# A decoder block on eight cores: the normalised input transposed by DMA on the sync queue, with new order tables

### Which function is being tuned?

```
h = rms_norm(x, pre_norm_g)                       # x: 8 x 4096 x 1024 float32
proj = h @ w_in                                   # 1024 -> 6656
rnn_x, rnn_gate, q, k, v, attn_gate, merge_logits = split(proj)
c = causal_depthwise_conv(rnn_x, conv_w, conv_b)  # width 4
y_rnn = rg_lru(c, ...)                            # block-diagonal gates, linear recurrence over time
br_rnn = (y_rnn * silu(rnn_gate)) @ w_rnn_out
y_attn = sliding_window_sink_attention(q, k, v)   # window 128, 16 query heads, 4 kv heads, ALiBi, sinks
br_attn = (y_attn * silu(attn_gate)) @ w_attn_out
g_rnn, g_attn = split(sigmoid(merge_logits + b_gate))
out = (g_rnn * br_rnn + g_attn * br_attn) @ w_out
return x + rms_norm(out, post_norm_g)
```

### What was edited?

The transposes move from PE and ACT to the DMA engines. SP, at the word `Ft` of PE's table, waits for `h` and issues one DMA transpose of 128 x 1024 bf16 from `hb` into `hT` (semaphores `ht0` to `ht3`, one for each tile of a chunk). The PE step `Ft`, its eight matmuls and its bank, and the ACT copy are gone. PE's K0 waits for `ht0` to `ht3`, and `Fq` on ACT waits on `ht...` where it waited for PE. All order tables are written anew; only their starts are shown.

```diff
-    if ph in ("RX", "RG", "K", "Q", "V", "AG", "T", "PV", "YT", "O", "Ft"):
+    if ph in ("RX", "RG", "K", "Q", "V", "AG", "T", "PV", "YT", "O"):
@@ sync
+            def transpose_h(ch, tt):
+                N = ch * 4 + tt
+                e.wait_ge(S["h"], N + 1)
+                if ch:
+                    e.wait_ge(S["ht%d" % tt], 16 * ch)
+                if ch >= 2 and tt == 0:
+                    e.wait_ge(S["tiles"], ring["ml", ch - 2, 15][0] + 1)
+                e.dma_start_transpose(out=hT[ch % 2][:, :, tt * 128:(tt + 1) * 128], in_=hb[N % 2][:]).then_inc(S["ht%d" % tt], 16)
...
+                elif ph == "Ft":
+                    transpose_h(ch, i)
@@ tensor
             def K(ch, i):
                 if i == 0:
                     for tt in range(4):
-                        wait_read(e, ("Ft", ch, tt))
+                        e.wait_ge(S["ht%d" % tt], 16 * (ch + 1))
...
-            def Ft(ch, tt):
...
-                for d in range(8):
-                    ins = e.transpose(bb[:, d * 128:(d + 1) * 128], hb[N % 2][:, d * 128:(d + 1) * 128], ident[:])
-                ins.then_inc(S["tiles"], 1)
@@ scalar
                     if N >= 2:
-                        wait_tile(e, ("Ft", (N - 2) // 4, (N - 2) % 4))
+                        e.wait_ge(S["ht%d" % ((N - 2) % 4)], 16 * ((N - 2) // 4 + 1))
...
-                elif ph == "Ft":
...
-                    e.activation(out=hT[ch % 2][:, :, i * 128:(i + 1) * 128],
-                                 in_=bank(("Ft", ch, i))[:].bitcast(BF16).rearrange("p (d t) -> p d t", d=8),
-                                 func=AF.Identity).then_inc(freed(("Ft", ch, i)), 1)
@@ FIRST_TENSOR
-    Ft0 LX0 LX1 Ft1 LX2 LD0 Ft2 Ft3 LX3 K0 RX0 LX0+ Q0 Q1 RX1 S0 RG0 Q2 Q3 T0 K1 S1 LX1+ GA0 RG1 RX2 S2 V0 V1 S3 S4 Q4 T1 LX2+ GA1
+    LX0 LX1 LD0 Ft0 LX2 Ft1 LX3 LX0+ K0 Ft2 Ft3 RG0 Q0 Q1 RX0 Q2 Q3 S0 RX1 RX2 LX1+ RG1 K1 GA0 T0 S1 S2 S3 V0 T1 T2 RX3 T3 Ft0+ S4
@@ FIRST_SCALAR
-    Fq0 Ft0 Fq1 C0 Fq2 C1 Fq3 Ft1 C2 C3 Ft2 Ft3 C4 K0 RX0 Q0 Fq0+ Q1 RX1 C5 RG0 S0 CB0 Q2 Q3 GA0 C6 RG1 S1 K1 CB1 C7 RX2 C8 S2 C9 V0
+    Fq0 C0 C1 Fq1 C2 Fq2 Fq3 Fq0+ RG0 C3 Q0 C4 C5 RX0 K0 Q1 Q2 Q3 S0 C6 C7 RX1 K1 CB0 C8 RX2 GA0 RG1 S1 S2 S3 V0 RX3 C9 C10 CB1 C11
```

More of the change, by code:

```diff
@@ new lines @@
+    V1 AG0 Q4 LX2+ PV0 AG1 GA1 S5 ML0 PV1 AG2 T4 T5 S6 Q5 AG3 RX4 S7 Q6 Ft1+ YT0 YT1 PV2 S8 T6 T7 GA2 Q7 RX5 S9 LX3+ YT2 RG2 ML1
+    LX0++ Ft2+ RG3 Ft3+ GA3 S10 RX6 RX7 AG4 PV3 T8 T9 S11 K0+ T10 PV4 S12 AG5 AG6 RG4 S13 GA4 LX1++ AG7 GA5 YT3 S14 T11 Q0+ Q1+ K1+
+    PV5 RG5 S15 T12 Q2+ Q3+ RX0+ RX1+ AG0+ AG1+ T13 T14 GA6 GA7 S0+ T15 YT4 YT5 PV6 PV7 RG6 AG2+ V0+ S1+ YT6 AG3+ S2+ RG7 V1+ RX2+
+    RX3+ Q4+ S3+ Q5+ RG0+ RG1+ GA0+ YT7 GA1+ S4+ T0+ MO0 S5+ MO1 T1+ T2+ ML2 Q6+ ML3 T3+ PV0+ RX4+ S6+ Q7+ PV1+ MO2 MO3 GA2+ RX5+
@@ L69 @@
+    YT0+ T4+ T5+ S7+ ML4 ML5 S8+ PV2+ MO4 MO5 GA3+ AG4+ S9+ T6+ T7+ RG2+ AG5+ AG6+ PV3+ YT1+ AG7+ S10+ LX2++ RX6+ YT2+ ML6 GA4+
+    S11+ RX7+ T8+ RG3+ T9+ LX3++ Ft0++ Ft1++ ML7 PV4+ S12+ GA5+ RG4+ RG5+ MO6 MO7 LD1 S13+ LR0 YT3+ YT4+ Ft2++ Ft3++ ML0+ T10+ S14+
+    LR1 O0 GA6+ T11+ LX0+++ O1 O2 O3 GA7+ LR2 O4 S15+ O5 PV5+ T12+ O6
 """.split()
 TENSOR = """
-    T13- O7-- RG6- PV6- K0 Q0 Q1 RX0 T14- K1 S0 Q2 T15- RX1 YT5- LX1+ Q3 PV7- RG7- S1 ML1- V0 YT6- S2 T0 GA0 ST0-- AG0 YT7- S3 T1 Q4
-    AG1 RX2 Q5 V1 S4 T2 LR3-- AG2 T3 MO0- ST1-- GA1 S5 AG3 PV0 RX3 RG0 ML2- RG1 MO1- T4 Q6 LX2+ MO2- PV1 RX4 S6 LR0- ML3- T5 RG2 GA2
@@ L74 @@
-    YT0 S7 RX5 T6 Q7 MO3- S8 GA3 PV2 RG3 ST2-- ML4- S9 LX3+ MO4- ML5- YT1 ML6- ST3-- LR1- T7 MO5- GA4 S10 T8 RX6 PV3 ML7- S11 RX7
-    AG4 RG4 RG5 T9 Ft0+ S12 AG5 GA5 PV4 MO6- T10 YT2 S13 AG6 YT3 LR2- Ft1+ AG7 YT4 MO7- ML0 GA6 O0- Ft2+ GA7 LX0++ S14 O1- O2- T11
-    Ft3+ O3- PV5 O4- T12 O5- S15 O6-
+    K0 O7-- RG6- Q0 T13- Q1 K1 PV6- RX0 RX1 ST0-- S0 Q2 T14- T15- YT5- Q3 PV7- RG7- ML1- S1 Q4 V0 S2 GA0 T0 ST1-- Q5 AG0 YT6- AG1
+    AG2 LX1+ RX2 GA1 V1 YT7- S3 T1 AG3 T2 S4 RG0 MO0- T3 PV0 LR3-- RX3 PV1 MO1- S5 LX2+ ML2- S6 RG1 ML3- Q6 MO2- GA2 S7 Q7 RX4 T4
@@ L77 @@
+    T5 RG2 YT0 RG3 S8 MO3- LR0- RX5 PV2 GA3 ML4- S9 T6 LX3+ T7 MO4- ML5- YT1 ML6- MO5- S10 GA4 ML7- S11 T8 T9 PV3 RX6 YT2 Ft0+ S12
+    RX7 Ft1+ GA5 RG4 RG5 AG4 PV4 AG5 MO6- AG6 T10 AG7 YT3 MO7- ST2-- LR1- S13 ML0 YT4 GA6 Ft2+ GA7 S14 Ft3+ ST3-- T11 O0- O1- O2-
+    O3- LR2- PV5 T12 O4- S15 O5- O6- LX0++
 """.split()
 LAST_TENSOR = """
-    K0 O7-- RG6- Q0 Q1 T13- ST0-- RX0 T14- RX1 S0 ST1-- K1 PV6- Q2 T15- Q3 YT5- RG7- V0 PV7- S1 ML1- S2 Q4 YT6- V1 Q5 YT7- T0 AG0
-    GA0 S3 T1 AG1 RX2 AG2 S4 GA1 T2 PV0 MO0- AG3 S5 Q6 MO1- RX3 T3 S6 ML2- LR3-- RG0 Q7 PV1 T4 S7 MO2- S8 ST2-- ML3- RG1 T5 ML4- T6
@@ L82 @@
[L82 to L85, removed]
+    RG6- O7-- K0 Q0 Q1 K1 RX0 RX1 T13- T14- ST0-- Q2 T15- PV6- ST1-- ST2-- YT5- RG7- PV7- S0 Q3 Q4 S1 ML1- S2 YT6- V0 Q5 AG0 S3 T0
@@ new lines @@
+    AG1 AG2 YT7- GA0 V1 T1 S4 LR3-- RX2 RX3 GA1 AG3 S5 MO0- PV0 T2 MO1- ML2- S6 T3 ML3- PV1 T4 Q6 S7 MO2- MO3- Q7 RG0 T5 T6 S8 RG1
+    ML4- MO4- LR0- S9 T7 YT0 RX4 RG2 RG3 PV2 RX5 GA2 GA3 S10 PV3 YT1 ML5- MO5- RX6 T8 T9 S11 ML6- LR1- LR2- YT2 AG4 RX7 RG4 GA4 AG5
+    S12 MO6- GA5 ML7- PV4 YT3 T10 T11 ST3-- MO7- S13 AG6 AG7 S14 RG5 S15 PV5 T12 GA6 RG6 RG7 O0- YT4 O1- O2- YT5 T13 T14 O3- GA7
+    PV6 LR3- ML0 ST0- T15 LR0 O4- PV7 O5- O6- O7- YT6 YT7 ML1 ML2 MO0 MO1 MO2 MO3 ML3 MO4 ML4 ST1- ML5 MO5 ML6 ST2- ML7 MO6 MO7 O0
@@ L93 @@
[L93 to L96, removed]
@@ L100 @@
 SCALAR = """
[L101 to L104, removed]
+    CB0 S1 Q4 V0 GA0 CB1 S2 YT6- AG0 Fq0+ Q5 AG1 AG2 RX2 YT7- GA1 V1 RG0 AG3 S3 RS0 S4 RX3 S5 S6 ML2- Fq1+ RG1 ML3- CB2 CB3 Q6 Q7
@@ L112 @@
+    O2 O3 O4 O5 O6 O7
 """.split()
 FIRST_VECTOR = """
[L115 to L118, removed]
```

90 lines of the change are left out of this document (42 added, 48 removed).

### Where does the old version spend its time?

How to read it: one execution, slowest core, us unless ns; L and a number is a source line. 1 busy time by engine, 2 the same in 40 slices (tenths; PEclk the granted TensorE clock), 3 DMA queues, 4 the chain that set the end, 5 groups by cost and what they waited for, 6 DMA issues and landing times.

```text
span 1364.5 us, 33875 instructions; the slowest of 8 cores (1345.7 to 1364.5 us)
## 1 busy us (share of the span) xinstructions
PE 1256.0 (92%) x8704; PEld 702.1 (51%) x8704; DVE 1072.6 (79%) x2646; ACT 890.4 (65%) x2122; POOL 452.4 (33%) x615
## 2 busy tenths in 40 slices
PE   1978889888999999999999999999999999998997
PEld 1434444436544565446554565446554565444644
DVE  3668898888768986898788987798778978789824
ACT  4668768677646775668666686668666686556512
POOL 1224234342234331444233341353223432333213
PEclk9989999998999999999999999999999999999999
DMA  9987449875555433573454453573365444352473
GB/s 261 260 271 263 171 124 312 276 239 192 188 186 178 159 129 140 177 253 129 149 200 163 155 186 134 177 248 140 114 214 185 156 171 155 132 206 96 142 263 139
DMA packets 69593, 253.51 MB, mean 186 GB/s; under 512 B 7840, under 2 KB 7968, under 8 KB 69408
## 3 DMA queue, kind: packets, MB, share of 16 engines
...
## 4 chain that ended last, share of the span: by engine, by line
PE 77%; DMA 7%; issue 6%; DVE 5%; ACT 3%; POOL 1%; SPq 1%; DVEq 0%; ACTq 0%; POOLq 0%
PE bk L424 50%; PE bk L547 8%; PE bk L433 7%; PE sbk L485 3%; DMA wring<-scr 3%; PE bk L495 2%; DMA xres<-wP 2%; PE bk L458 2%; PE bk L511 2%; DMA xt<-x 1%; PE bk L469 1%; PE bk L521 1%; PE bk L471 1%; PE bk L559 1%; DMA scr<-wring 1%
## 5 line engine op out<-in xcount | busy, mean ns | idle before, releaser
L424 PE MATMUL bk<-hT,wring 128*128 128x512 bf16 x2688 | 625.1, 384 | 27.3 <-DVE TG L789 9.3
L424 PEld LDWEIGHTS bk<-hT,wring 128*128 128x128 bf16 x2688 | 254.9, 99 | 322.9 <-issue 56.2
L699 ACT ACTIVATE probs<-SC,nm 128x129 bf16<-128x129 f32 x512 | 198.9, 398 | 24.0 <-PE bk L424 13.5
L769 DVE SCALAR_TENSOR_TENSOR cacc<-xr,pv,cacc 128x512 f32<-128x512 f32 x192 | 166.4, 867 | 36.8 <-POOL xr L935 15.7
L952 POOL TENSOR_TENSOR e<-At 128x512 f32<-128x512 f32 x64 | 70.3, 1099 | 290.8 <-ACT At L650 290.7
L715 ACT ACTIVATE Mt<-bk,dc 128x512 f32<-128x512 f32 x128 | 83.8, 686 | 103.9 <-PE bk L424 90.6
L836 DVE CUSTOM_DVE_ANT_0 SC<-sbk,dmask_sb,dc 128x128 f32<-128x128 f32 x512 | 149.4, 348 | 0.7 <-DVE sbk L832 0.2
L433 PE MATMUL bk<-wring,hT 128*128 128x256 bf16 x1024 | 125.4, 277 | 5.5 <-ACT At L644 5.5
L547 PE MATMUL bk<-wring,mrg 128*128 128x256 bf16 x1024 | 120.7, 274 | 6.7 <-POOL mrg L972 5.3
L424 PE MATMUL bk<-ygr,wring 128*128 128x512 bf16 x512 | 121.0, 379 | 3.1 <-DMA wring<-scr 2.3
L972 POOL TENSOR_TENSOR mrg<-Mt 128x512 bf16<-128x512 f32 x64 | 86.0, 1345 | 108.0 <-DVE Mt L877 107.6
...
## 6 DMA issues: line engine op xcount, KB each, us to landing
wring<-scr SPq DMA_DIRECT2D x266, 512.0 KB, 5.6
xres<-wP SPq DMA_DIRECT2D x50, 512.0 KB, 10.6
scr<-wring POOLq DMA_DIRECT2D x38, 512.0 KB, 8.9
xt<-x SPq DMA_DIRECT2D x32, 512.0 KB, 5.9
xres<-x SPq DMA_DIRECT2D x32, 512.0 KB, 6.4
out<-xres SPq DMA_DIRECT2D x32, 512.0 KB, 7.9
stgx<-wP SPq DMA_DIRECT2D x26, 512.0 KB, 9.7
gpre<-gbc SPq DMA_DIRECT2D x1, 512.0 KB, 7.2
```

What stands on the lines that cost most here:

```text
L424: ins = e.matmul(bank(key)[:], lhsT=ws[:, d, j * 128:(j + 1) * 128], rhs=rhs[:, d, :], start=(d == 0), stop=(d == 7))
L699: e.activation(out=P(H)[:, k, 0:129], in_=SC[s][:, k, :], func=AF.Exp, scale=-1.0, bias=nm[s][:, k:k + 1], accum_out=den[U % 2][:, c:c + 1 ...
L769: ins = e.scalar_tensor_tensor(out=cacc[n % 2][:], in0=xr[n % 2][:, k:k + TC], scalar=pv[:, PV_CW + i * 4 + k:PV_CW + i * 4 + k + 1], in1= ...
```

### What were the times without the change?

| | us |
|---|---|
| median of 3 runs | 1369.35 |
| lowest, highest | 1366.01, 1372.08 |
| span of the profiled execution, slowest core (core 3) | 1364.5 |
| span of its fastest core (core 7) | 1345.7 |
| PE busy in the span | 1256.0 (92%) |
| DVE busy | 1072.6 (79%) |
| ACT busy | 890.4 (65%) |
| POOL busy | 452.4 (33%) |
| mean DMA rate | 186 GB/s |

### What happened to the run time?

New time over old: 0.9872, so faster.

The changed kernel took **1352.2 us** against 1367.7 us of the kernel before on the same chip, a ratio of 0.9872 with the interval [0.9832, 0.9913]; run again later beside other kernels, 0.9843 [0.9829, 0.9858]. It is faster by 1.3 to 1.6%, 17 to 21 us. The forecast was 1367, no change that can be measured, in a range from 1350 to 1408: the time lies in the range, near its lower end, and the direction was missed. One point (0.01) is 13.7 us. Where two differences are given, they are against 0.9872 and 0.9843.

A forecast was written before the change was run, and what follows sets the result against it. PE was taken as the bound in late chunks, but not in the first 480 us. Terms -12.6 - 5.9 + 13 + 3 = -2.5 us took the median from 1369.35 to 1366.9, rounded 1367; range 1350 to 1408.

The forecast's parts named there:

- PE's time: 32 Ft steps leave PE; 28 behind the first K0 at 0.45 us each take 12.6 us off the path.
- ACT's relief: 32 copies into hT leave ACT; only PE's waits on these copies count, 5.9 us gained.
- A transpose's time: DMA transpose of 256 KB from issue to landing: 5.6 us on a free queue, range 2.0 to 13.5.
- Room at K0: In late chunks the last transpose may take 8.5 us before K0 is late, so it is hidden.
- The start: First chunk: transposes 2 and 3 land behind seven transfers, K0 at 44 instead of 32 us; +13 us, bounds +8 and +25.
- The second chunk: K0 of the second chunk late by 3 us, as the queue still carries staging loads; bounds 0 and 6.
- The other moves of the tables: Same steps in another order in the new tables: taken as 0 us, bounds -8 and +12.
- slow transposes: Rival 1: transposes slow and serial, over 8.5 us each, delaying K0 of each chunk and ACT's Fq; 1411 us, chance 0.18.
- that the tables lose: Rival 3: late chunks wait for banks, 2 us a chunk on top of the start's +13; 1381 us, chance 0.15.
- the faster rival: Rival 2: the start is hidden or new tables win back 10 idle us of the first 480; 1354 us, chance 0.22.

The follow-up runs named there:

- runs with two and three transposes: The changed kernel with tile 3 transposed twice, or three times, one after the other, from the third chunk on: 0.9878 and 1.0077 of the kernel before.
- kernel with the start on PE: The changed kernel, but the first chunk's tiles transposed by PE and copied by ACT, all tables starting in the old order: 1333.2 us, 0.9775 of the kernel before.
- early start: The changed kernel with the first chunk's transposes of tiles 2 and 3 moved ahead of the second staging loads on SP: 0.9795 of the kernel before.
- kernel without late transposes: The changed kernel with the DMA transposes left out from the third chunk on, only its time used: 0.9815 of the kernel before.
- new order with PE's Ft: The kernel before with the new order tables, PE transposes and ACT copies kept at new places, and tiles 2 and 3 early at the start: 1.0014.
- old order with the relief: Old order tables without Ft steps, DMA transposes left out from the second chunk on, later chunks reading the first chunk's hT: 1.0018 of the kernel before.

### Why was the prediction right and where it was wrong?

- **PE's time** (-12.6): right. Busy time fell by 14.5 us, which is 32 x 0.45, and 28 such steps put back cost 9 to 13.
- **ACT's relief** (-5.9): wrong in size; it is worth 11 to 15 us. The step that failed is to count only the waits that name ACT's copy. ACT runs its table in order, so 1 us more in it can move every eviction behind it, and the waits then carry other names. With the work put back, PE's waits on ACT behind the first K0 are 25.5 us against 18.8 (12.8 in the later run), and those that grew name Mt and xr:

```profile
PE bk L437 <- ACT Mt L717: 4.5, 1, 4.5
PE bk L437 <- ACT xr L631: 4.1, 2, 3.2
```

- **A transpose's time** (5.6 us on a free queue, bounds 2.0 and 13.5): too long in size, without harm. On a free queue it is 3.1 us; that the median of all 32 is 5.6 is luck, since it mixes these with transposes that stood behind other transfers, and in the later run it is 4.8. The longest, at the start, is 17.9, outside the bounds. The Trainium skill, VectorE: DVE Perf Modes, section The three transpose paths, has 1309 ns for one 128 x 128 block; the fastest transpose of eight blocks landed in 3.1 us, so the figure doesn't add up block by block, and its rival fell. The figure of 261 GB/s of the Trainium skill, DMA: Bandwidth & Descriptors, section Latency and other measured facts, would be, as an estimate, 1.0 us for 256 KB; the transpose that had the queue to itself took 1.35 us of the 16 engines, 194 GB/s, so the measurement decides: the page's figure was not reached here.
- **Room at K0** (8.5 us): right, 8.4 in the trace, and the runs with two and three transposes lie on either side.
- **The start** (+13, with K0 at 44): the mechanism was right, shown by moving two words. K0 was later than worked out, 50.9: the seven transfers ahead were over at 48.7 us and not at 41.5, and the forecast had left POOL's 1 MB out of the queues. Its step after that, two transposes of 0.8 us, held (0.9 us apart). The kernel with the start on PE has its K0 back at 32.1 us and is 9 to 13 us faster, so of the 19 us by which K0 is late half to two thirds are paid, where the forecast had all of them paid: the term came out about right by two errors, one on each side.
- **The second chunk** (+3): 0 in the changed kernel, which had no wait there; 5.1 us with the early start, and 3.5 in the kernel without late transposes.
- **The other moves of the tables** (0, bounds -8 and +12): against 0.9872 the parts are -9 for PE, -11 for ACT and +13 for the start, -7 together, where -17 were measured; against 0.9843 they are -13, -15 and +9, -19 of -21. So 2 to 10 us are left for the order and the banks. They are seen in PE's waits behind the first K0, by what ended them: 12.9 us on DMA before and 3.9 now (0.4 in the later run), 33.6 on DVE and 25.0 now (25.4), 5.3 on POOL and 2.6 now, 20.2 on ACT and 18.8 now (12.8). Which table did this wasn't tested.
- **What turned the direction.** The forecast's sum was -2.5 us, the measured change -17 to -21. The difference is ACT's relief (5 to 9 us too small), the second chunk (3 us that didn't come) and the order and banks (2 to 10 us, put at 0); none of them alone does it. The order also matters as a condition that the sum hadn't: with the DMA transposes in the old order the kernel is 51 us slower than before, with the new order 17 to 21 faster. That the order multiplies the worth of the relief is not shown: the new order with PE's Ft (1.0014) has its Ft at places of mine, and the old order with the relief (1.0018) has a start with some 12 idle us of its own.
- The share of idle time ahead of K0 was also misread: of its 32 us PE worked 4, so 53 idle us and not 49 lay behind K0 in the first 480.

The rivals: slow transposes fell; that the tables lose fell; of the faster rival the sign came true, by tables and ACT and not by a hidden start. Open is what holds the old order back in late chunks once Ft is gone, how the 2 to 10 us divide between banks and order, and whether POOL's transfers made K0 late.
